# Three raw weight slots and five half slots in place of four and four, in a two-model float32 kernel

## The chip, the cores and the metric

The kernel runs on one core of a Trainium2 chip. The metric is the device time of one execution in microseconds (us), smaller is better. All inputs and outputs are float32. 256 tokens go through two models one after the other, and nearly all of the work is the product of these 256 rows with some 460 MB of weights, each of which is read once from HBM.

## What is computed

The reference, cut to the products and to what this change touches:

```python
# model 1, one layer, D = 2048, T = 256
mod = silu(c) @ w_ada + b_ada                     # w_ada: 2048 x 12288
sh1, sc1, g1, sh2, sc2, g2 = split(mod, 6)
h = rmsnorm(x, norm1_g) * (1 + sc1) + sh1
proj = h @ w_in                                   # 2048 x 5456
merged = [stick-breaking attention of 8 heads, top-64 sparse attention of 8 heads]
x = x + g1 * (merged @ w_out)                     # 2048 x 2048
h2 = rmsnorm(x, norm2_g) * (1 + sc2) + sh2
x = x + g2 * ((silu(gate) * val) @ w_down)        # [gate, val] = causal conv of h2 @ w_up, 2048 x 11008
x = rmsnorm(x, final_norm_g)
# model 2, two layers
proj = rmsnorm(x) @ w_in_2[l]                     # 2048 x 6726
# forgetting attention, latent attention (w_uq_2, w_ukv_2), differential attention
x = x + [three gated outputs] @ w_out_2[l]        # 2048 x 2048
out = rmsnorm(x, final_norm_g_2)
```

`mod` belongs to one row `c` only, so its weight w_ada (100 MB) is read for a product with one vector.

## The kernel before

**Products in three terms.** TensorE (PE) multiplies in a rounded float32 form. To keep float32 accuracy, every weight W is split into a rounded high part WHI and a rounded rest WLO = W − WHI, and every left side into HH and HLO. A product is HH·WHI + HLO·WHI + HH·WLO, three matmuls in place of one (`three_terms`, matmuls at L320 and L321; the loop of w_up has its own at L1657, L1659 and L1669).

**The ring of weights.** The weights pass through the kernel as 347 slots, numbered gs, in one fixed order: 44 slots of model 1's w_in (0 to 43), then w_out, w_up, w_down and model 2. A slot is two halves, q = 2gs and 2gs + 1. Four stations handle it:

- SyncE (SP) issues the load of the whole slot into RAWT, a ring of RAW slots of 8 KB in each partition (`slot_sp` at L571 for w_in and model 2, `chunk_sp` at L513 for w_up, `half_load` at L861 for w_out and w_down). It first waits until VectorE has finished the slot whose place it takes (`lo_done`, L499, L566, L860).
- ScalarE (ACT) makes the high part of a half: `hi`, a copy to the rounded type at L303, into WHI, a ring of HL halves of 4 KB. It waits for the load (`raw_in`) and until PE has used the half whose place it takes (`mm_done`, L301).
- VectorE (DVE) makes the rest: `lo`, a subtraction at L311, into WLO, a ring of HL halves likewise.
- PE waits for both parts, does its matmuls on the half and counts `mm_done`.

**The modulation vector beside it.** After its first four units, the vector `mod` is not made by PE but by DVE: multiply-adds of a 128x1024 piece of w_ada with a column of silu(c) (`ada_mac`, L397; the first of a unit is L394). This text calls each of them a mac, and numbers them m. Each needs a 512 KB load of w_ada (`ada_load`, L366) into a ring of four places, so the load of mac m waits until mac m − 4 is done (`ada_mac`). 69 macs stand beside slots 11 to 43, at the half that the list `MAC_AT` gives; on DVE they stand ahead of the `lo` of that half. 27 more stand beside w_out and after it.

**The order on SP.** SP issues all loads, of slots and of w_ada, in one written order, and an issue that waits holds up all behind it. The load of mac m stands right behind the load of the slot that `load_after` (L641) names, three slots beyond the one beside which mac m − 4 stands:

```python
return 11 if m < 4 else max(12, MAC_AT[m - 4] // 2 + 3)
```

With k the slot beside which mac m − 4 stands, the load of mac m is thus issued behind the load of slot k + 3. In slots 29 to 41, which the prediction comes to, there are two or three macs in each slot, 35 and two first ones of a unit in all.

Of the kernel before, what the change touches and what calls it, by code (L numbers as in the profile page):

```python
# [56 lines left out]
V_N1, V_SB, V_DS, V_N2, V_NG, V_MQ, V_MK, V_SL, V_FN, V_CB = 0, 16, 24, 32, 48, 80, 88, 92, 94, 110  # L57
V_W = V_CB + 4 * 2 * FT

RAW = 4  # L60
HL = 4
GR = 1024


# [29 lines left out]
def build_program(nc, x, c, positions, w_ada, b_ada, norm1_g, w_in, sb_norm_g, dsa_norm_g, w_out, norm2_g,  # L94
# [7 lines left out]
    with ctx:  # L102
        def sb(name, cols, dt=F32):
            return ctx.enter_context(nc.sbuf_tensor(name, [P, cols], dt))
# [9 lines left out]
        BIG = sb("BIG", 2 * W2)  # L114
        RAWT = sb("RAWT", RAW * 2 * GR)
        WHI, WLO = sb("WHI", HL * GR, F32R), sb("WLO", HL * GR, F32R)
        AD = sb("AD", 5 * 1024)
# [11 lines left out]
        def S(name):  # L129
            if name not in sems:  # L130
                sems[name] = ctx.enter_context(nc.semaphore(name))
            return sems[name]

        raw_in = [S(f"raw_in{i}") for i in range(RAW)]
        ada_in = [S(f"ada_in{i}") for i in range(4)]
# [39 lines left out]
        def ge(eng, sem, v):  # L175

            if isinstance(v, int) and v <= 0:
                return
            eng.wait_ge(sem, v)
# [82 lines left out]
        for l in range(2):  # L262
# [7 lines left out]
            g += 16  # L270
        uses, filled = [], [0] * RAW
        for gs in range(g):
            filled[gs % RAW] += 16 * loads.get(gs, 1)
            uses.append(filled[gs % RAW])

# [5 lines left out]
        def raw_slot(gs):  # L281
            return RAWT[:, (gs % RAW) * 2 * GR:(gs % RAW + 1) * 2 * GR]

# [12 lines left out]
        def hi(act, gs, reg, per_slot, j, size):  # L296

            q = 2 * gs + j
            if j == 0:
                act.wait_ge(raw_in[gs % RAW], reg * per_slot + uses[gs])  # L300
            ge(act, S("mm_done"), reg * 2 + (q - 3))  # L301
            r = raw_slot(gs)[:, j * size:(j + 1) * size]
            act.activation(WHI[:, (q % HL) * GR:(q % HL) * GR + size], r, ACT.Copy).then_inc(S("hi_done"), 1)  # L303

        def lo(dve, gs, reg, j, size):
# [3 lines left out]
            r = raw_slot(gs)[:, j * size:(j + 1) * size]  # L309
            h = WHI[:, (q % HL) * GR:(q % HL) * GR + size]  # L310
            dve.tensor_tensor(WLO[:, (q % HL) * GR:(q % HL) * GR + size], r, h.bitcast(F32), ALU.subtract)\  # L311
               .then_inc(S("lo_done"), 1)
# [39 lines left out]
        def ada_load(sp, u, kt):  # L352

            t = u * KT + kt
            if ada_head(u) or isinstance(u, int) and u == 4 and kt < 4:
                ge(sp, S("ada_pe"), t - (11 if ada_head(u) else 3))
            else:
                ge(sp, S("ada_mac"), ada_done(u, kt) - 3)
            if ada_head(u):
                src = wada_v[:, kt, 0:4096].rearrange("p (v n) -> p v n", v=2)[:, :, 512 * u:512 * u + 512]  # L360
                dst = ada_slot(u, kt).rearrange("p (v n) -> p v n", v=2)
            else:
                dst = ada_slot(u, kt)
                src = wada_v[:, kt, u * 1024:u * 1024 + 1024] if isinstance(u, int) else \
                    wada_v[:, kt, bass.ds(u * 1024, 1024)]
            sp.dma_start(dst, src).then_inc(head_in[t % 12] if ada_head(u) else ada_in[kt % 4], 16)  # L366
# [117 lines left out]
        def ada_kts(part, s8):  # L484


            if part == 3:
                return range(12 + s8, 13 + s8) if s8 < 4 else range(0)
            return range(4 * part + s8 // 2, 4 * part + s8 // 2 + s8 % 2)

        def slot_of(ph, it, par, s):
            gs, reg = ph.g0 + ph.spc * par + s, it * (2 * ph.spc)
            return (gs + reg, 0) if isinstance(it, int) else (gs, reg)

        def chunk_sp(sp, ph, it, par, n=None, ada=None, turned_by=0):
            n = n or ph.n
            for s in range(ph.spc):
                gs, reg = slot_of(ph, it, par, s)
                ge(sp, S("lo_done"), reg * 2 + 2 * (gs - 3))  # L499
                rows, s0 = min(4, ph.kts) * P, (s + turned_by) % 4  # L500
                src = ph.w[s0 * 4 * P:s0 * 4 * P + rows, :].rearrange("(k p) n -> p k n", p=P)
                rs, sem = raw_slot(gs), raw_in[gs % RAW]
                if not ph.gates:
                    cs = it * (2 * ph.n) + par * ph.n
                    sl = slice(cs, cs + n) if isinstance(cs, int) else bass.ds(cs, n)
                    dst = rs[:, 0:(rows // P) * n].rearrange("p (k n) -> p k n", n=n)
                    sp.dma_start(dst, src[:, :, sl]).then_inc(sem, 16)
                else:
                    dst = rs[:, 0:4 * n].rearrange("p (k v n) -> p k v n", v=2, n=n // 2)
                    for v in range(2):  # L510
                        cs = it * ph.n + (par * (ph.n // 2) + v * DFF)
                        sl = slice(cs, cs + n // 2) if isinstance(cs, int) else bass.ds(cs, n // 2)
                        sp.dma_start(dst[:, :, v, :], src[:, :, sl]).then_inc(sem, 16)  # L513
                if ada is not None:
                    for kt in ada_kts(ada[1], par * 4 + s):
                        ada_load(sp, ada[0], kt)

        def chunk_act(act, ph, it, par, n=None, before=None):
            for s in range(ph.spc):
                gs, reg = slot_of(ph, it, par, s)  # L520
                for j in range(2):
                    if before and 2 * s + j in before:
                        before[2 * s + j](act)
                    hi(act, gs, reg, 8 if ph.gates else 4, j, ph.kg * (n or ph.n))
# [38 lines left out]

        def slot_sp(sp, pc, gs, s):

            ge(sp, S("lo_done"), 2 * (gs - 3))  # L566
            kn, o = min(4, pc.kts), 0
            src = pc.w[s * 4 * P:(s * 4 + kn) * P, :].rearrange("(k p) n -> p k n", p=P)
            dst = raw_slot(gs)[:, 0:kn * pc.n].rearrange("p (k n) -> p k n", n=pc.n)
            for c0, n in pc.cols:  # L570
                sp.dma_start(dst[:, :, o:o + n], src[:, :, c0:c0 + n]).then_inc(raw_in[gs % RAW], 16)  # L571
                o += n

        def head_sp(sp, i):
            c, s = HEAD[i]
            slot_sp(sp, first_pieces[c], prod["w_in"].g0 + i, s)

        def head_hi(act, q):
            hi(act, prod["w_in"].g0 + q // 2, 0, 4, q % 2, 2 * 496)
# [4 lines left out]
        def head_pe(pe, q):  # L584
# [3 lines left out]
            for k in range(2):  # L588
                kt = 2 * gi + k
                o = (q % HL) * GR + k * n  # L590
                for h in range(2):
# [92 lines left out]
        def piece_sp(sp, pc, ahead):  # L684
            for s in range(pc.spc):
                if (pc.k, s) in ahead:
                    ahead[pc.k, s]()
                slot_sp(sp, pc, pc.g0 + s, s)

        def piece_act(act, pc, before):  # L690
            for gi in range(2 * pc.spc):
                for fn in before.get(gi, ()):
                    fn(act)
                hi(act, pc.g0 + gi // 2, 0, 4, gi % 2, pc.kg * pc.n)
# [7 lines left out]
        def piece_pe(pe, pc, after, stat=None):  # L702
            b, n = pc.cn % 2, pc.n
            hh, hl = (LATH, LATL) if pc.kts < 16 else (HHv, HLv)
            for gi in range(2 * pc.spc):
# [7 lines left out]
                for k in range(pc.kg):  # L713
                    kt, o = pc.kt0 + gi * pc.kg + k, (q % HL) * GR + k * n
                    for t in range(pc.tt):
# [141 lines left out]

        def half_load(sp, gs, j, src):
            if j == 0:
                ge(sp, S("lo_done"), 2 * (gs - 3))  # L860
            sp.dma_start(raw_slot(gs)[:, j * GR:(j + 1) * GR], src).then_inc(raw_in[gs % RAW], 16)  # L861

        def down_load(sp, i):
            half_load(sp, place["w_down"][0] + i // 2, i % 2, w_down[0][i * P:(i + 1) * P, 0:GR])

        def kout(eng, who, name, w, kts, src, tally, macs=None, wait=None, beside=None, second=None,
# [14 lines left out]
            for i in range(2 * kts):  # L881
# [6 lines left out]
                if who == "sp":  # L888
                    if i not in ahead:
                        half_load(eng, gs, j, w[kt * P:(kt + 1) * P, c * GR:(c + 1) * GR])  # L890
# [869 lines left out]
        def run_up(eng, who, prep, stat=None, tally=None):  # L1760

            def pair(it, pars, ada=None, stat=None, gate=False):
                for par in pars:
# [4 lines left out]
                    pc = None if first else (it * 2 + (par - 1))  # L1768
                    if who == "sp":
                        chunk_sp(eng, up, it, par, n, ada, 2 if n else 0)  # L1770
                    elif who == "pe":
                        if first:
# [1241 lines left out]
```

## Time and profile before

| | |
|---|---|
| median of three runs | 2075.75 us (2075.69 to 2077.24) |
| the profiled execution: its own time | 2075.17 us |
| the profiled execution: span of the trace | 2073.3 us |
| PE busy | 2033.4 us (98%) |
| PE weight load busy | 1842.6 us (89%) |
| DVE busy | 1401.1 us (68%) |
| ACT busy | 1008.6 us (49%) |
| moved by DMA | 462.98 MB, mean 223 GB/s |

The span is the time from the first to the last recorded instruction; 1.9 us of the execution's own time lie around it. Busy shares are means over the whole span, over stages with different limits: the 40 slices of the profile show DVE and DMA at nine tenths and more between 100 and 450 us, and at five to seven tenths afterwards. The chain of waits is followed back from the last instruction, and names for each stretch of the span the engine that set the pace there.

### The profile page before, as it was taken

To read this page: it belongs to the slowest core of one execution; us is meant where nothing else is said; L and a number is where in the kernel's file an instruction comes from. 1 tells how busy PE (TensorE), PEld (TensorE's weight loads), DVE (VectorE), ACT (ScalarE), POOL (GpSimd) and SP (SyncE) were. 2 spreads that over 40 slices of the span, in tenths; PEclk is the share of its full clock that TensorE was granted. 3 is DMA by queue.
4 is the path that set the end of the run, shared out by engine and by line. 5 is a ranking of instruction groups with operands and counts; after the bars stand their busy time and mean duration, and the time that the engine had idled before them with its cause. 6 is when DMAs were issued, how large, how long until landed. Compare 5 with 4: busy or idle time off the path is not lost.

```text
span 2073.3 us, 33943 instructions
## 1 busy us (share of the span) xinstructions
PE 2033.4 (98%) x13968; PEld 1842.6 (89%) x13968; DVE 1401.1 (68%) x2175; ACT 1008.6 (49%) x1498; POOL 131.2 (6%) x110
## 2 busy tenths in 40 slices
PE   6999999999999999999999999999999999999998
PEld 2679998879999999998888899999988999999986
DVE  2358999887777677656676576456576655565666
ACT  2334446545445445445555465444565545444554
POOL 0100000022000000000020102000001120000100
PEclk9999999999999999999999999999999999999999
DMA  9999798686777778557655456544555556445453
GB/s 362 387 389 334 249 395 320 235 306 204 238 240 240 244 235 265 185 158 270 193 183 203 155 179 205 174 163 144 173 192 179 167 154 218 166 163 175 163 198 127
DMA packets 267686, 462.98 MB, mean 223 GB/s; under 512 B 21638, under 2 KB 160268, under 8 KB 267020
## 3 DMA queue, kind: packets, MB, share of 16 engines
q1 hardware_dynamic: 265976, 460.12, 65.6%
q8 instruction: 111, 1.82, 0.4%
q10 hardware_dynamic: 1556, 0.68, 0.1%
q14 instruction: 43, 0.35, 0.0%
HBM read 458.62 MB, written 2.13 MB: 222 GB/s over the span
## 4 chain that ended last, share of the span: by engine, by line
PE 85%; DVE 7%; DMA 4%; ACT 2%; issue 1%; SPq 1%; POOL 0%; DVEq 0%; ACTq 0%; POOLq 0%
PE PS L321 35%; PE PS L320 20%; PE PS L1657 7%; PE PS L1669 7%; PE PS L1659 7%; DVE WLO L311 3%; DMA AD<-w_ada 2%; PE PS L1495 2%; DMA RAWT<-w_in 1%; DVE BIG L397 1%; DMA BIG<-w_ada 1%; ACT WHI L303 1%; PE PS L1318 1%; PE PS L1509 1%; PE PS L1521 1%
## 5 line engine op out<-in xcount | busy, mean ns | idle before, releaser
L311 DVE TENSOR_TENSOR WLO<-RAWT,WHI 128x1024 fp32r<-128x1024 f32 (+7 forms) x694 | 827.2, 1202 | 329.8 <-ACT WHI L303 329.1
L303 ACT ACTIVATE WHI<-RAWT 128x1024 fp32r<-128x1024 f32 (+7 forms) x694 | 693.1, 1015 | 380.6 <-PE PS L1669 190.8
L321 PE MATMUL PS<-WHI,HH 128*128 128x512 f32 (+5 forms) x1264 | 487.0, 385 | 1.5 <-POOL HLO L1343 0.7
L321 PE MATMUL PS<-WHI,HLO 128*128 128x512 f32 (+5 forms) x1264 | 479.3, 379 | 0.0
L321 PE MATMUL PS<-WLO,HH 128*128 128x512 f32 (+5 forms) x1264 | 326.4, 380 | 0.8 <-DVE WLO L311 0.8
L1657 PE MATMUL PS<-HH,WHI 128*128 128x256 f32 x1376 | 320.0, 278 | 0.3 <-ACT HH L1337 0.3
L1659 PE MATMUL PS<-HLO,WHI 128*128 128x256 f32 x1344 | 314.2, 277 | 0.0
L320 PE MATMUL PS<-HH,WHI 128*128 128x256 f32 x1280 | 308.6, 283 | 0.0
L320 PE MATMUL PS<-HLO,WHI 128*128 128x256 f32 x1280 | 302.7, 278 | 0.0
L321 PEld LDWEIGHTS PS<-WHI,HH 128*128 128x128 f32 x1264 | 237.5, 188 | 44.9 <-issue 6.2
L321 PEld LDWEIGHTS PS<-WLO,HH 128*128 128x128 f32 x1264 | 236.3, 188 | 40.0 <-DVE WLO L311 1.6
L321 PEld LDWEIGHTS PS<-WHI,HLO 128*128 128x128 f32 x1264 | 237.7, 188 | 36.8 <-issue 0.2
L1657 PEld LDWEIGHTS PS<-HH,WHI 128*128 128x128 f32 x1376 | 256.6, 188 | 1.4 <-issue 0.8
L1659 PEld LDWEIGHTS PS<-HLO,WHI 128*128 128x128 f32 x1344 | 252.5, 188 | 0.0
L320 PEld LDWEIGHTS PS<-HH,WHI 128*128 128x128 f32 x1280 | 241.1, 188 | 1.9 <-issue 1.7
L320 PEld LDWEIGHTS PS<-HLO,WHI 128*128 128x128 f32 x1280 | 241.2, 188 | 0.2
L1669 PE MATMUL PS<-HH,WLO 128*128 128x256 f32 x1376 | 185.3, 277 | 0.0
L320 PE MATMUL PS<-HH,WLO 128*128 128x256 f32 x1280 | 174.4, 279 | 1.6 <-DVE WLO L311 1.5
L1669 PEld LDWEIGHTS PS<-HH,WLO 128*128 128x128 f32 x1376 | 169.6, 188 | 0.0
L320 PEld LDWEIGHTS PS<-HH,WLO 128*128 128x128 f32 x1280 | 159.1, 188 | 2.6 <-DVE WLO L311 2.4
L1559 ACT ACTIVATE WK<-PS 128x384 f32<-128x384 f32 x40 | 19.7, 491 | 186.1 <-PE PS L1509 186.1
L397 DVE SCALAR_TENSOR_TENSOR AD<-AD,SM 128x1024 f32<-128x1024 f32 x71 | 91.8, 1293 | 6.7 <-DMA AD<-w_ada 6.0
(362 smaller groups left out, 1709.0 us busy)
## 6 DMA issues: line engine op xcount, KB each, us to landing
RAWT<-w_in SPq DMA_DIRECT2D x96, 1024.0 KB, 5.2
RAWT<-w_up SPq DMA_DIRECT2D x168, 512.0 KB, 4.8
AD<-w_ada SPq DMA_DIRECT2D x152, 512.0 KB, 6.5
RAWT<-w_out SPq DMA_DIRECT2D x96, 512.0 KB, 4.8
RAWT<-w_down SPq DMA_DIRECT2D x86, 512.0 KB, 4.5
BIG<-w_ada SPq DMA_DIRECT2D x40, 512.0 KB, 11.6
RAWT<-w_in SPq DMA_DIRECT2D x16, 832.0 KB, 4.5
RAWT<-w_in SPq DMA_DIRECT2D x16, 512.0 KB, 4.8
```

The lines of the kernel that those rows point to most:

```text
L303: act.activation(WHI[:, (q % HL) * GR:(q % HL) * GR + size], r, ACT.Copy).then_inc(S("hi_done"), 1)
L311: dve.tensor_tensor(WLO[:, (q % HL) * GR:(q % HL) * GR + size], r, h.bitcast(F32), ALU.subtract)\
L320: return pe.matmul(o, weight, feat, start=start, stop=stop) if stationary else \
L321: pe.matmul(o, feat, weight, start=start, stop=stop)
L397: dve.scalar_tensor_tensor(acc, w, CS[:, kt:kt + 1], acc, ALU.mult, ALU.add)\
L1318: mm = eng.transpose(pb[:, (2 * j + h) * P:(2 * j + h + 1) * P], src(j, h), ident)
L1495: mm = eng.matmul(blk(scores(both[k], m + k), hf), l, r, start=z == 0, stop=z == len(prs[0]) - 1)
L1509: mm = eng.transpose(bank(1)[:, z * P:(z + 1) * P], PR[b][:, z * P:(z + 1) * P], ident)
L1521: eng.matmul(o[:, 0:T], job["v"](0), pt[:, 0:T], start=True, stop=False)
L1657: pe.matmul(o, WHI[:, wt[k, t]], HHv[:, kt, :], start=gi + k == 0 and t % 2 == 0, stop=False)
L1659: pe.matmul(o, WHI[:, wt[k, t]], HLv[:, kt, :], start=False, stop=False)
L1669: mm = pe.matmul(ffn_tile(par, t), WLO[:, wt[k, t]], HHv[:, kt, :], start=False, stop=gi + k == 8 and t % 2 == 1)
```

## The change

Two constants change, and five waits that were written with the number of places in them are now written by the constants. RAWT becomes three slots, 24 KB in each partition in place of 32, and WHI and WLO become five halves each, 40 KB together in place of 32; the sum stays.

```diff
-RAW = 4
-HL = 4
+RAW = 3
+HL = 5
...
             if j == 0:
                 act.wait_ge(raw_in[gs % RAW], reg * per_slot + uses[gs])
-            ge(act, S("mm_done"), reg * 2 + (q - 3))
+            ge(act, S("mm_done"), reg * 2 + (q - (HL - 1)))
...
-                ge(sp, S("lo_done"), reg * 2 + 2 * (gs - 3))
+                ge(sp, S("lo_done"), reg * 2 + 2 * (gs - (RAW - 1)))
```

The second of these lines stands in `chunk_sp`, and the same edit in `slot_sp` and `half_load`. The load of slot gs used to wait for `lo` of slot gs − 4, and now waits for `lo` of slot gs − 3. The `hi` of half q used to wait until PE was done with half q − 4, and now until it is done with half q − 5. `load_after` and all other orders stay.

No engine's instructions move. On ACT only the waits differ; the piece below is its first difference, at the head of model 1's w_in, with slots 1 to 3:

```order
 L303 ACTIVATE WHI<-RAWT 128x992 [waits raw_in1]
 L303 ACTIVATE WHI<-RAWT 128x992
-L303 ACTIVATE WHI<-RAWT 128x992 [waits mm_done,raw_in2]
+L303 ACTIVATE WHI<-RAWT 128x992 [waits raw_in2]
 L303 ACTIVATE WHI<-RAWT 128x992 [waits mm_done]
```

The first half that waits for PE is the sixth in place of the fifth. On SP the rows are the same in both, beside the slots in which most macs stand; of the change:

```order
L571 DMA RAWT<-w_in 128x4x512 [waits lo_done]
L366 DMA AD<-w_ada 128x1024 [waits ada_mac] x3
L571 DMA RAWT<-w_in 128x4x512 [waits lo_done]
L366 DMA AD<-w_ada 128x1024 [waits ada_mac] x2
L571 DMA RAWT<-w_in 128x4x512 [waits lo_done]
```

What moved is the count for which the first row of each group waits: two halves more.

## Rows read from the trace of the kernel before

**Rows 1.** The page: busy time by engine, and the chain of waits by engine.

```profile
PE 2033.4 (98%) x13968; PEld 1842.6 (89%) x13968; DVE 1401.1 (68%) x2175; ACT 1008.6 (49%) x1498; POOL 131.2 (6%) x110
...
PE 85%; DVE 7%; DMA 4%; ACT 2%; issue 1%; SPq 1%; POOL 0%; DVEq 0%; ACTq 0%; POOLq 0%
```

**Rows 2.** Windows: stretch, us, busy us of each engine, granted clock, DMA share, GB/s.

```profile
131.00:180.00 49.00, 48.51 (x252) 43.64 (x253) 42.02 (x50) 24.53 (x35) 0.44 (x1) 1.00 1.03 390
244.20:329.60 85.40, 83.45 (x585) 75.65 (x584) 83.42 (x128) 37.04 (x70) 0.00 (x0) 1.00 0.99 370
465.00:2073.00 1608.00, 1595.73 (x11129) 1490.17 (x11129) 1054.54 (x1616) 803.88 (x1208) 106.68 (x90) 1.00 0.59 192
```

**Rows 3.** Lines of DVE, 244.21 to 329.6 us: busy us, mean ns, idle before.

```profile
L311 DVE TENSOR_TENSOR WLO<-RAWT,WHI 128x1024 fp32r<-128x1024 f32 x26 | 31.5, 1211 | 0.0
L397 DVE SCALAR_TENSOR_TENSOR BIG<-AD,SM,BIG 128x1024 f32<-128x1024 f32 x20 | 25.6, 1279 | 0.5
L397 DVE SCALAR_TENSOR_TENSOR AD<-AD,SM 128x1024 f32<-128x1024 f32 x15 | 19.2, 1279 | 1.4 <-DMA AD<-w_ada 1.0
```

**Rows 4.** Waits of SP, 224 to 345 us: total us, times, longest.

```profile
SPq L366 <- DVE BIG L397: 46.7, 26, 3.4
SPq L571 <- DVE WLO L311: 24.5, 15, 4.9
```

**Rows 5.** Timeline of SP, loads of slots 34 and 35: start us, us.

```profile
258.50 0.38 SPq L571 DMA_DIRECT2D RAWT<-w_in  x1
259.70 4.72 SPq L366 DMA_DIRECT2D AD<-w_ada  x3
265.77 0.38 SPq L571 DMA_DIRECT2D RAWT<-w_in  x1
```

**Rows 6.** Timeline of DVE, slot 31's macs and second half; last half of slot 43.

```profile
261.38 2.68 DVE L397 SCALAR_TENSOR_TENSOR AD<-AD,SM 128x1024 f32<-128x1024 f32 x2 [0.52 <-DMA AD<-w_ada]
...
264.53 1.22 DVE L311 TENSOR_TENSOR WLO<-RAWT,WHI 128x1024 fp32r<-128x1024 f32 x1
...
340.29 1.22 DVE L311 TENSOR_TENSOR WLO<-RAWT,WHI 128x1024 fp32r<-128x1024 f32 x1
```

**Rows 7.** DMA issues from 224, 190 and 258 us: KB each, median us to landing.

```profile
RAWT<-w_in SPq DMA_DIRECT2D x1, 1024.0 KB, 5.1
...
AD<-w_ada SPq DMA_DIRECT2D x1, 512.0 KB, 3.2
...
RAWT<-w_in SPq DMA_DIRECT2D x1, 1024.0 KB, 9.1
```

**Rows 8.** Timeline of SP, slots 20 and 21.

```profile
167.28 4.98 SPq L366 DMA_DIRECT2D AD<-w_ada  x3
172.94 0.38 SPq L571 DMA_DIRECT2D RAWT<-w_in  x1
```

**Rows 9.** Timeline of DVE, macs at slots 17 and 18.

```profile
170.62 1.28 DVE L397 SCALAR_TENSOR_TENSOR AD<-AD,SM 128x1024 f32<-128x1024 f32 x1 [0.98 <-DMA AD<-w_ada]
...
175.88 1.28 DVE L397 SCALAR_TENSOR_TENSOR AD<-AD,SM 128x1024 f32<-128x1024 f32 x1 [1.78 <-DMA AD<-w_ada]
```

**Rows 10.** Chain of waits, 177 to 196 us: start us, us, engine and line.

```profile
177.21 5.01 PE PS L321 x24
...
190.32 5.65 PE PS L320 x48
```

**Rows 11.** Timeline of PE: its use of a low part, in slot 31 and slot 43.

```profile
265.80 1.21 PE L320 MATMUL PS<-HH,WLO 128*128 128x256 f32 x8
...
346.02 1.08 PE L321 MATMUL PS<-WLO,HH 128*128 128x512 f32 x4
```

**Rows 12.** The page: PE's matmuls on low parts, idle time before them.

```profile
L321 PE MATMUL PS<-WLO,HH 128*128 128x512 f32 (+5 forms) x1264 | 326.4, 380 | 0.8 <-DVE WLO L311 0.8
...
L320 PE MATMUL PS<-HH,WLO 128*128 128x256 f32 x1280 | 174.4, 279 | 1.6 <-DVE WLO L311 1.5
```

**Rows 13.** The page: loads of w_up, and us to landing.

```profile
RAWT<-w_up SPq DMA_DIRECT2D x168, 512.0 KB, 4.8
```

More of the change, by code:

```diff
@@ L564, in slot_sp @@
         def slot_sp(sp, pc, gs, s):
-            ge(sp, S("lo_done"), 2 * (gs - 3))
+            ge(sp, S("lo_done"), 2 * (gs - (RAW - 1)))
             kn, o = min(4, pc.kts), 0
@@ L859, in half_load @@
             if j == 0:
-                ge(sp, S("lo_done"), 2 * (gs - 3))
+                ge(sp, S("lo_done"), 2 * (gs - (RAW - 1)))
             sp.dma_start(raw_slot(gs)[:, j * GR:(j + 1) * GR], src).then_inc(raw_in[gs % RAW], 16)
```

## Prediction

> **What bounds the kernel now.** Read first the page's busy times and its chain of waits [rows 1]: PE is busy 98% of the span and holds 85% of the chain, DVE holds 7% and DMA 4%. So the question is where the chain is not PE's, and whether the change touches that place. The windows [rows 2] answer it. After 465 us PE works 1595.73 of 1608.00 us and the DMA share is 0.59: nothing but PE counts there. From 244.2 to 329.6 us, slots 29 to 41, three things are full at once: DVE 83.42 of 85.40 us, the DMA queue 0.99, PE 83.45. A window before it, 131 to 180 us, has the DMA share at 1.03 and DVE at 42.02 of 49.00. The lines of DVE [rows 3] say what fills it in slots 29 to 41: 26 `lo` (31.5 us) and 35 macs (25.6 + 19.2 us), and it already waited 1.0 us for loads of w_ada. So loads arrive there with nothing to spare. The granted clock is 1.00 in all three windows; the clock plays no part.
>
> **How a load of w_ada gets onto the queue.** In the waits of SP [rows 4], SP spends 46.7 us waiting for one form of the macs (a ring place of AD) and 24.5 us for `lo` (a ring place of RAWT). The timeline [rows 5] gives the pattern: the load of slot 34 goes out at 258.50, three loads of w_ada follow from 259.70 over 4.72 us, each as its mac ends, then the load of slot 35 at 265.77. That 265.77 is the end of the second half of slot 31: its `lo` began at 264.53 and took 1.22 [rows 6]. Thus before, the loads freed by the macs of slot k go out during slot k.
>
> **The change, part by part.**
>
> *RAW 4 to 3.* The load of slot k + 3 now waits for the end of slot k, call it E(k), and not for E(k − 1). Behind it on SP are the loads of w_ada whose places the macs of slot k freed. They used to leave one by one during slot k; now SP stands at the slot's load until E(k), and all leave together, behind 1024 KB. Who waits for them is DVE: with four places, the last mac or two of slot k + 1 needs the first or second of these loads, and `lo` of that half, then E(k + 1), come after it. So the slots get a period of their own: load, mac, `lo`, next load.
>
> Its price: a 1024 KB slot issued into a short queue landed 5.1 us after issue [rows 7]. A 512 KB load behind it comes 512 KB / 390 GB/s [rows 2] = 1.35 us later: the first load of w_ada 6.45 us after E(k), the second 7.8. From there the mac takes 1.28 [rows 3], `lo` 1.2, and some 0.3 goes to small softmax instructions between them (DVE's 83.42 less 31.5, 25.6 and 19.2 is 7.1 us in 13 slots, about half of it behind the wait). A slot whose last mac needs the first load then lasts 9.2 us, one that needs the second 10.55. By `MAC_AT`, slots 29, 35, 36, 38, 39 and 41 are of the first kind, 30 to 34, 37 and 40 of the second: 6 × 9.2 + 7 × 10.55 = 129.1 us against 85.4. **+43.7 us.** The queue does not stretch it: a batch of at most 2.5 MB needs 6.7 us at 390 GB/s, less than the period.
>
> Bounds: if w_ada landed as fast as when it is alone, 3.2 us [rows 7], behind a slot that takes its 2.7 us of transfer, it would be 5.9 and 7.3, 0.5 us per slot less: −7. If batches stayed as late as in the full queue of before, where the slot took 9.1 us [rows 7], each slot could grow by up to 2.3 us more when half of that delay remains: +30. I take the short queue, since the wait itself empties it: a load is issued only when DVE has used up the ones before.
>
> The Trainium skill, "DMA: Bandwidth & Descriptors", section "Anatomy of one DMA — SWDGE (gpsimd) path", fits one transfer as 2.0 us plus its bytes at 436 GB/s. That gives 4.4 us for the slot, 5.6 and 6.8 for the loads behind it, an estimate 0.9 us per slot lower, some 12 us less in all. Its 3.2 us for 512 KB alone is the row's 3.2 [rows 7]; its 4.4 is below the row's 5.1, and the row decides.
>
> *The same in slots 16 to 18.* The third load of the run that starts at 167.28 serves the mac at 175.88, which already waited 1.78 us for it [rows 8, 9]. Now it goes out behind the load of slot 20, at E(17), which is the 172.94 of [rows 8] plus about 2 us, since the mac at 170.62 [rows 9] is itself behind slot 19's load. 175 + 6.45 = 181.3: 5.4 us late. From 177.21 on the chain is PE's own matmuls, which begin as that mac's `lo` ends [rows 10], so it stays: **+5.4** (0, if the thinner queue lands everything in time, to +9, if both delays add in full). In slots 19 to 28 `MAC_AT` has one mac per slot or fewer, so that four places are four slots ahead; nothing there. Before slot 15 the queue is the bound (1.03): a load issued 3 us later finds 3 us less in front of it; nothing.
>
> *Cushion.* PE is not tied to DVE at the end of slot 43: DVE's `lo` ended at 341.51 [rows 6], PE's matmuls on that low part at 347.1 [rows 11], 5.6 us later. When DVE sets the pace, as in slot 31 (265.75 to 267.01, rows 6 and 11), the lag is 1.3. The difference is absorbed first: **−4.3**.
>
> *HL 4 to 5.* ACT and DVE may stand one half further ahead of PE. It is worth something only where PE waits for a part. PE's matmuls on low parts waited 0.8 and 1.5 us for DVE in the whole execution [rows 12]: **−2.3**, between 0 and −12.3, which is all that PE is idle after 465 us [rows 2].
>
> *RAW elsewhere.* After 465 us loads land in 4.8 us [rows 13], and PE takes 5.6 us for a slot (1608 us [rows 2] for the 287 slots behind w_in's 44 and w_out's 16). With three slots a load still goes out about two slots of PE's work, 11 us, ahead. The loads of w_ada there serve one mac to every two slots, so four ring places are some 45 us, against a delay of 5.6. Beside w_out the macs stand behind `lo`, which gives their loads two halves more; 0 to +5, taken as 0.
>
> Sum against the profiled execution: 2075.17 + 43.7 + 5.4 − 4.3 − 2.3 = 2117.7 us. The median of the runs lies 0.6 us above that execution, so **2118.3 us**, 2.0% slower. A measurement of this kernel can tell about 0.2%, 4 us, from no change.
>
> **Rivals.**
>
> 1. *Faster, 2068 us.* The place is PE's waits for the parts of a half: the fifth half gives back the 2.3 us of [rows 12] and a few of the other idle 12.3 us [rows 2], some 8 us, and the third slot costs nothing because the loads of w_ada arrive in time. The point from which it decides: the loads would have to land within some 3 us of E(k), about the 3.2 us of one load alone [rows 7], without the slot in front. Against: the slot is in front on the same queue.
> 2. *No change, 2075.8 us.* The stretch is PE's after all: PE is as busy there as DVE (83.45 and 83.42 us), and later starts of loads fall into slack. For it stands the 98% of [rows 1]. Against: DVE itself must stretch by half, and the cushion is only 4.3 us. The Trainium skill, "Perfetto Trace Analysis", section "Identifying the Most-Contended Engine", takes the engine with the highest true utilization as the one that decides, with weight loads for PE; 89% against DVE's 68% [rows 1] would give this case. The window [rows 2], with DVE at 83.42 of 85.40 us, speaks against it.
> 3. *Half as much, 2096 us.* DVE's waits and the queue's own waits overlap: batches also free the queue, so that slot loads land sooner and every second slot escapes. 22 us of the 43.7 remain. The 5.1 us was taken with a queue that was short already, which is against it.
> 4. *More, 2146 us.* Batches stay as late as in the full queue: the +30 above, rounded down by the cushion.
>
> **How the numbers follow.** Forecast 0.70, rival 1 0.03, rival 2 0.05, rival 3 0.12, rival 4 0.10. The range for 8 in 10: the forecast's own bounds are 2118.3 − 7 − 5.4 = 2106 below (with the far end of HL's term 2096, but the three ends hardly fall together) and 2118.3 + 3.6 + 5 = 2127 above. I extend them upward to rival 4, and downward part of the way to rival 3: 2100 to 2146. Rivals 1 and 2 are left out, and half of 3. Faster by over 0.2%: 0.03; within: 0.05; slower: 0.92.
>
> **What would show it.** In the new trace, DVE's wait for loads of w_ada grows from 1.0 us [rows 3] to some 40 in slots 29 to 41; SP's wait at slot loads for `lo` grows and its wait for macs all but goes; on SP, the loads of w_ada follow the slot's load in a burst of about 1.5 us; the DMA share of the stretch falls from 0.99 to about 0.66 (85.4 / 129.1); slot ends come every 9.2 to 10.6 us. After 465 us the duration stays within 3 us of before. It is wrong if the loads in a burst land within 4 us of E(k), if PE and not DVE ends the slots, or if the time is lost after 465 us.

## The result, and the profile after

The changed kernel takes 2145.43 us (median of 5 runs, 2143.38 to 2146.68), against 2075.75 us before: ratio 1.0328, 95% interval 1.0317 to 1.0339. It is 3.3% slower. The forecast was 2118.3 us, 2.0% slower, in a range of 2100 to 2146 us: the sign came out, and the mechanism of the largest term did. The result is 27 us above the forecast and 0.6 us inside the upper end of the range; some 20 us of the loss stood in no term of the sum.

The page of the changed kernel, the lines that answer to [rows 1]:

```profile
span 2143.6 us, 33942 instructions
...
PE 2056.2 (96%) x13968; PEld 1854.9 (87%) x13968; DVE 1399.7 (65%) x2175; ACT 1002.8 (47%) x1498; POOL 132.3 (6%) x110
...
PE 73%; DMA 11%; DVE 9%; issue 3%; ACT 2%; SPq 1%; POOL 0%; DVEq 0%; ACTq 0%
```

The work is the same; DVE's busy time differs by 1.4 us. What is new is waiting: DMA holds 11% of the chain in place of 4%, PE 73% in place of 85%. PE's 13968 matmuls also took 22.8 us more of busy time; the last section comes back to that. The span grew by 70.3 us.

The windows answer to [rows 2] (stretch, us, busy us by engine, granted clock, DMA share, GB/s); the first is slots 29 to 41:

```profile
251.40:380.50 129.10, 101.15 (x608) 87.52 (x606) 84.41 (x128) 39.37 (x73) 0.00 (x0) 0.91 0.69 255
...
540.00:2142.00 1602.00, 1588.16 (x11043) 1480.84 (x11041) 1037.90 (x1598) 793.15 (x1198) 103.17 (x88) 1.00 0.59 192
```

Slots 29 to 41 took 129.10 us where they took 85.40 [rows 2]. DVE did the same 128 instructions, and the DMA share fell from 0.99 to 0.69. The last 1602 us look like the 1608 of before, with PE busy but for some 14 us.

DVE's lines in that stretch, which answer to [rows 3] (busy us, mean ns, idle before):

```profile
L311 DVE TENSOR_TENSOR WLO<-RAWT,WHI 128x1024 fp32r<-128x1024 f32 x26 | 31.6, 1215 | 0.0
L397 DVE SCALAR_TENSOR_TENSOR BIG<-AD,SM,BIG 128x1024 f32<-128x1024 f32 x20 | 25.7, 1283 | 26.0 <-DMA AD<-w_ada 25.6
L397 DVE SCALAR_TENSOR_TENSOR AD<-AD,SM 128x1024 f32<-128x1024 f32 x15 | 19.2, 1282 | 18.6 <-DMA AD<-w_ada 18.2
```

The waits of SP in the same stretch (total us, times, longest), against [rows 4]; the first line is from before, 244.2 to 329.6 us:

```profile
SPq L571 <- DVE WLO L311: 12.9, 12, 1.3
...
SPq L571 <- DVE WLO L311: 104.0, 13, 9.1
SPq L366 <- DVE BIG L397: 6.5, 7, 5.0
SPq L366 <- DVE AD L397: 1.5, 6, 0.3
```

Before, SP stood mostly at loads of w_ada, waiting for macs. Now it stands at 13 slot loads, one in each slot, 8 us each. DVE's waits for w_ada went from 1.0 us to 25.6 + 18.2 = 43.8.

One batch in full. SP's timeline at the end of slot 31, the load of slot 34 and what follows it, against [rows 5]:

```profile
281.55 0.38 SPq L571 DMA_DIRECT2D RAWT<-w_in  x1
281.97 1.76 SPq L366 DMA_DIRECT2D AD<-w_ada  x3
```

The DMA issues of the windows 281 to 282 and 282 to 282.3 us (KB each, us from issue to landing; the second row is the first load of w_ada):

```profile
RAWT<-w_in SPq DMA_DIRECT2D x1, 1024.0 KB, 5.0
AD<-w_ada SPq DMA_DIRECT2D x1, 512.0 KB, 5.9
```

DVE's timeline in slot 32:

```profile
287.85 2.67 DVE L397 SCALAR_TENSOR_TENSOR AD<-AD,SM 128x1024 f32<-128x1024 f32 x2 [3.66 <-DMA AD<-w_ada]
290.44 0.16 DVE L1570 RECIPROCAL SM<-SM 128x2 f32<-128x2 f32 x1
290.52 1.20 DVE L311 TENSOR_TENSOR WLO<-RAWT,WHI 128x1024 fp32r<-128x1024 f32 x1
```

The slot's load landed 5.0 us after issue, the first load of w_ada at 281.97 + 5.9 = 287.87, 6.3 us after E(31), and DVE began its two macs in that moment. The `lo` ended at 291.72, and at 291.75 SP issued the next slot's load. That is the loop of the forecast, with 6.3 for 6.45 us.

**Where the 70.3 us lie.** From the counts of `mm_done` in each trace one reads when PE finished each slot. The difference to before, and by how much it grew in each stage, for all kernels run (us, from the profiled executions):

| stage (slots) | after | RAW 3, HL 4 | order only | early beside w_in | early, w_out too | all early | all early, HL 4 | all early, slot 44 first | before, slot 44 first |
|---|---|---|---|---|---|---|---|---|---|
| 0 to 18 | +7.2 | +8.3 | +11.0 | 0.0 | −0.3 | −0.2 | −0.1 | −0.3 | +0.3 |
| 19 to 28 | 0.0 | 0.0 | 0.0 | 0.0 | 0.0 | 0.0 | 0.0 | 0.0 | 0.0 |
| 29 to 41 | +39.3 | +41.0 | +39.9 | −0.3 | −0.1 | −0.4 | +0.4 | −0.2 | +0.1 |
| 42 to 44 | +3.6 | +3.2 | +4.5 | 0.0 | +2.8 | +0.5 | +2.4 | 0.0 | 0.0 |
| 45 to 59, w_out | +7.2 | +7.6 | 0.0 | +7.4 | 0.0 | 0.0 | 0.0 | 0.0 | 0.0 |
| 60, first of w_up | +6.5 | +4.9 | 0.0 | +5.5 | +0.5 | +1.0 | +1.0 | +0.6 | −0.1 |
| 61 to 149 | 0.0 | −0.5 | 0.0 | 0.0 | −0.2 | +0.1 | 0.0 | −1.0 | −0.4 |
| 150, w_down | +4.3 | +1.8 | 0.0 | +3.9 | +2.1 | 0.0 | +0.2 | 0.0 | 0.0 |
| 151 to 343 | +0.1 | 0.0 | 0.0 | 0.0 | 0.0 | +0.1 | +0.1 | 0.0 | 0.0 |
| 344 to 346, the end | +2.2 | +2.2 | 0.0 | +2.2 | +2.2 | 0.0 | 0.0 | 0.0 | 0.0 |

The losses stand in five places in the first 540 us and in two later ones; there is nothing else in 2.1 ms. In DVE's own count, slots 29 to 41 grew by 43.7 us; PE took 4.4 of that out of its distance to DVE.

The places that were not in the sum show the same thing on the SP queue. Beside w_out, SP issues a half's load, a load of w_ada, a half, a load, all within 1.8 us, at the end of slot 55:

```profile
491.72 0.33 SPq L861 DMA_DIRECT2D RAWT<-w_out  x1
492.10 0.43 SPq L366 DMA_DIRECT2D AD<-w_ada  x1
492.57 0.43 SPq L861 DMA_DIRECT2D RAWT<-w_out  x1
493.05 0.43 SPq L366 DMA_DIRECT2D AD<-w_ada  x1
```

and DVE waits for the first of them at 499.58, 7.9 us after the batch began (DVE's timeline):

```profile
469.91 1.28 DVE L397 SCALAR_TENSOR_TENSOR AD<-AD,SM 128x1024 f32<-128x1024 f32 x1 [3.45 <-DMA AD<-w_ada]
...
499.58 1.28 DVE L397 SCALAR_TENSOR_TENSOR AD<-AD,SM 128x1024 f32<-128x1024 f32 x1 [2.67 <-DMA AD<-w_ada]
```

At the very end, the small load of the last norm's weight stands behind the last slot's load. SP issued that norm load at 2109.60 in place of 2035.09 us, 74.5 later where the rest of the kernel stood 68 later, and DVE's order has an instruction that needs it ahead of the last slots' `lo` (DVE's timeline of the changed kernel):

```profile
2117.43 0.69 DVE L1153 TENSOR_TENSOR X<-X,WK 128x512 f32<-128x512 f32 x1 [6.97 <-DMA WK<-final_norm_g]
```

Before, that wait was 0.29 us.

### The profile page after: what moved, and what is told of

Its sections match the earlier page's. It is cut to its first block, busy times and chain, and to the rows that moved or that the text cites. A ratio compares the mean times of both kernels' runs of the same rounds, so it can differ in the third digit from the quotient of the medians.

```text
span 2143.6 us, 33942 instructions
## 1 busy us (share of the span) xinstructions
PE 2056.2 (96%) x13968; PEld 1854.9 (87%) x13968; DVE 1399.7 (65%) x2175; ACT 1002.8 (47%) x1498; POOL 132.3 (6%) x110
## 4 chain that ended last, share of the span: by engine, by line
PE 73%; DMA 11%; DVE 9%; issue 3%; ACT 2%; SPq 1%; POOL 0%; DVEq 0%; ACTq 0%
PE PS L321 28%; PE PS L320 18%; DMA AD<-w_ada 8%; PE PS L1657 7%; PE PS L1669 7%; PE PS L1659 7%; DVE WLO L311 4%; PE PS L1495 1%; DMA BIG<-w_ada 1%; DVE AD L397 1%; ACT WHI L303 1%; DMA RAWT<-w_in 1%; DVE BIG L397 1%; PE PS L1318 1%; SPq L366 1%
## 5 line engine op out<-in xcount | busy, mean ns | idle before, releaser
L303 ACT ACTIVATE WHI<-RAWT 128x1024 fp32r<-128x1024 f32 (+7 forms) x694 | 685.8, 1014 | 314.3 <-PE PS L1669 141.5
L321 PE MATMUL PS<-WLO,HH 128*128 128x512 f32 (+5 forms) x1264 | 331.1, 384 | 20.9 <-DVE WLO L311 20.8
```

Of the source, the lines that this page charges most:

```text
L321: pe.matmul(o, feat, weight, start=start, stop=stop)
```

## The experiments

Theory: the time is lost because SP issues in order, so that small loads stand behind a slot load that is now held until E(k). The rivals: that the ring of three is too short for the weights themselves, and that the fifth half matters.

**Three slots alone.** From the changed kernel:

```diff
-HL = 5
+HL = 4
```

> The changed kernel with four half slots instead of five: three raw slots alone. Theory A (the fifth half is worth nothing, the whole loss comes from the loads that stand behind a held slot load): the same as the changed kernel, 2145 us within 4 us, and PE's time between slots 65 and 149 and between slots 151 and 343 the same within 1 us. Theory B (the prediction's term for the fifth half, 2.3 us, up to 12): slower than the changed kernel, 2148 to 2157 us. Theory C (the fifth half lets ACT's copies disturb the rest): faster, below 2141 us.

Measured: 2145.6 us (4 runs, 2143.8 to 2148.17), ratio to before 1.0334, interval 1.0319 to 1.035. The changed kernel has 2145.43. The two medians lie 0.2 us apart, as Theory A has it, and PE's time in the late stages differs by 0.5 us and 0.0. Four runs tell the two kernels apart to some 3 us only, so this run does not exclude a worth of 2.3 us; it shows that RAW alone brings the loss, to within that.

**The order alone.** From the kernel before, with its four slots and four halves:

```diff
-            return 11 if m < 4 else max(12, MAC_AT[m - 4] // 2 + 3)
+            return 11 if m < 4 else max(12, MAC_AT[m - 4] // 2 + 4)
```

> The kernel before, four raw slots and four halves, with nothing changed but that the load of mac m stands behind the load of slot k + 4 instead of k + 3, so that it goes out at E(k) behind 1024 KB, as in the changed kernel, while the ring keeps its four slots. Theory A (the order of SP's queue costs the time): in slots 17, 18 and 29 to 41 the same steps as in the changed kernel, +7.7 and +39 to +44 us, and what the cushion gives back, +3: 2122 to 2130 us. Theory B (the depth of the ring of raw slots costs it, since weights start one slot later): no change, 2072 to 2080 us.

Measured: 2129.0 us (4 runs), ratio 1.0253, interval 1.0236 to 1.027. The window of its slots 29 to 41, from the end of slot 28's `lo` to the end of slot 41's (columns as above):

```profile
255.17:382.35 127.18, 99.40 (x592) 87.08 (x592) 84.33 (x128) 37.22 (x70) 0.00 (x0) 0.88 0.69 253
```

DVE's waits in that stretch:

```profile
DVE BIG L397 <- DMA AD<-w_ada: 22.2, 7, 4.0
DVE AD L397 <- DMA AD<-w_ada: 19.8, 6, 4.0
```

With a ring of four and weights that start as early as ever, the stretch has nearly the duration (127.2 against 129.1), the DMA share and the waits (42.0 against 43.8) of the changed kernel, and nothing is lost after slot 44. So the place of the w_ada loads in SP's queue is enough to cause the loss beside w_in. One part came out larger than expected: 11.0 us up to slot 18 in place of 7.7. DVE's `lo` of slot 18 ended 9.3 us later than before, against 6.1 in the changed kernel; why is not shown.

**The order put right, with three slots.** From the changed kernel:

```diff
-            return 11 if m < 4 else max(12, MAC_AT[m - 4] // 2 + 3)
+            return 11 if m < 4 else max(12, MAC_AT[m - 4] // 2 + 2)
```

> The changed kernel (three raw slots, five halves) with the load of mac m behind the load of slot k + 2, so that it goes out as its ring place comes free; beside w_out nothing is changed. Theory A: the steps of slots 17, 18, 29 to 41 and 44 go, 50 us together; those beside w_out (+13.8), at slot 150 (+4.3) and at the end (+2.1) stay: 2092 to 2100 us. Theory B (a ring of three is too short for the weights themselves while the queue is full): little or nothing comes back, 2115 to 2145 us.

Measured: 2095.38 us (4 runs), ratio 1.0093, interval 1.0078 to 1.0108. SP's timeline, and a window about slots 29 to 41:

```profile
262.67 1.74 SPq L366 DMA_DIRECT2D AD<-w_ada  x2
265.77 0.38 SPq L571 DMA_DIRECT2D RAWT<-w_in  x1
266.96 4.38 SPq L366 DMA_DIRECT2D AD<-w_ada  x3
```

```profile
244.00:330.00 86.00, 84.01 (x589) 76.23 (x589) 84.55 (x129) 37.03 (x70) 0.00 (x0) 1.00 1.00 376
```

The loads of w_ada again go out one by one as macs end, the queue is full, and 50 us are back. Three slots are enough for the weights even at a DMA share of 1.00.

**The same beside w_out.** In addition:

```diff
-            at = [3] * 4 + [min(t + 7, 31) for t in MAC_OUT]
+            at = [3] * 4 + [min(t + 5, 31) for t in MAC_OUT]
```

> As the run with the loads of w_ada earlier beside w_in, and beside w_out too the loads of w_ada stand two halves earlier on SP (five halves behind the mac that frees the place, not seven). Theory A (beside w_out too the order costs the time): 13.8 us less than without it, 2079 to 2086 us. Theory B (beside w_out it is the later landing of the weights themselves, for which ACT waits in slots 52 to 63): within 4 us of the run without it, 2090 to 2100 us.

Measured: 2081.95 us (10 runs), ratio 1.0026, interval 1.0016 to 1.0035: 13.4 us less. DVE's waits from 345 to 470 us, without and with this edit; first the run without:

```profile
DVE AD L397 <- DMA AD<-w_ada: 7.9, 5, 2.9
...
DVE BIG L397 <- DMA AD<-w_ada: 2.7, 2, 1.4
```

With the edit, waits for w_ada are not among them; the longest total is DVE's wait for ACT:

```profile
DVE WLO L311 <- ACT WHI L303: 9.9, 4, 3.4
```

The steps beside w_out and at slot 60 fell from 12.9 to 0.5 us. That is Theory A again: beside w_out too it was the order.

**The rest.** In addition, the round trip of the second gate row goes behind slot 148's load, and the last norm's weight ahead of slot 346's:

```diff
-            for i in range(4):
+            for i in range(2):
                 down_load(sp, i)
             sp.wait_ge(S("ada_red"), 12)
             gate_row_out(sp, "sp", 1)
             for half in range(2):
                 gate_row_in(sp, 1, half, GROW2[half])
+            for i in range(2, 4):
+                down_load(sp, i)
...
+            def final_in(sp, kt):
+                if kt == 13:
...
-                kout(sp, "sp", f"w_out_2{l}", w_out_2[l], 16, None, ty)
+                kout(sp, "sp", f"w_out_2{l}", w_out_2[l], 16, None, ty, beside=final_in if l else None)
```

> Three raw slots and five halves, loads of w_ada earlier beside w_in and w_out as in the run before, and two more small loads moved ahead of a held slot load: the round trip of the second gate row stands behind the load of slot 148 instead of slot 149, and the last norm's weight ahead of the last slot's load instead of behind it. Theory A (all of the loss was small loads behind held slot loads): the steps at slot 150 (2.1 to 4.3) and at the end (2.2) go, 4 to 6 us less than without the two moves, 2074 to 2079 us, no different from the kernel before. Theory B (three slots are too few for slots 148 to 151 and the end themselves): within 2 us of the run without them, 2080 to 2083 us.

Measured: 2077.11 us (11 runs), ratio 1.0005, interval 0.9996 to 1.0014. The steps at slot 150 and at the end are gone. With the loads in the right places, the two changed rings together cost nothing that these runs can show.

**The same with four halves.** The one line HL = 4 again.

> The same with four halves. Theory A (the fifth half is worth nothing even where no load is late): within 2 us of the run with five. Theory B (its worth was hidden under the late loads): 2.3 us or more slower than with five, 2076 to 2083 us.

Measured: 2079.03 us (11 runs), ratio 1.0011, interval 1.0002 to 1.002. The medians lie 1.9 us apart, and the means of eleven runs each 2.0 us, with a standard error of 0.5: the kernel with five halves is faster, by some 1 to 3 us. Theory A's 2 us are just kept, but the fifth half is not worth nothing, and where its worth lies is open. In the profiled executions nearly all of PE's difference stands at slots 29 to 44, +0.8 and +1.9 us, with 0.2 after slot 60, where three quarters of the time lie; and a step of +2.8 us at slots 42 to 44 stands also in a run with five halves (early, w_out too). So that three slots cost nothing above may hold only together with the fifth half.

**Slot 44 ahead of the first gate row.** One more thing stood out: in the run with the edit beside w_out, PE lost 2.8 us at slot 44, whose load landed 2.9 us later, behind a round trip on SP.

```diff
             block1_input(sp, "sp", None)
+            for i in range(2):
+                half_load(sp, place["w_out"][0], i, w_out[0][W_OUT_ORDER[i] * P:(W_OUT_ORDER[i] + 1) * P, 0:GR])
             gate_row_out(sp, "sp", 0)
```

`kout` leaves these two loads out. It was tried on the run with all loads early and on the kernel before.

> The run with all loads early and five halves, and the load of slot 44, the first of w_out, ahead of the round trip of the first gate row on SP (5 to 7 us). Slot 44 lands late in all kernels so far, and PE's step there went with its landing (2.9 us later, 2.8 us of PE). Theory A (slot 44's landing sets PE's time there): 3 to 4.5 us less than without it, 2070 to 2075 us. Theory B (the softmax work on ACT and DVE ahead of slot 44 sets it): within 1.5 us of it.

> The kernel before with that one move, the load of slot 44 ahead of the first gate row's round trip. Theory A: 3 to 4.5 us faster than before, 2071 to 2073 us. Theory B: within 1.5 us of before.

Measured: 2075.7 us (11 runs), ratio 1.0000, interval 0.9991 to 1.0009, and 2074.77 us (11 runs), ratio 0.9991, interval 0.9982 to 0.9999. Theory A gave 3 to 4.5 us, and fails. The load went out 3.4 us earlier in the second (332.3 for 335.7 us), but its second half landed only 1.6 us earlier, since the queue still held loads of w_ada, and PE's step at slot 44 is 0.0. A late landing costs there; an earlier one gives nothing. The second is 1.6 us faster than before in the medians, and its interval just leaves out no change; its profile does not show where that comes from. No version was found that beats the kernel before by more than 0.1% in the medians.

## Why the prediction was right, and where it was not

- **What bounds slots 29 to 41, and the +43.7 us: the mechanism right, the sum right to a tenth with some luck.** 129.1 us were forecast and 129.10 came; the slot's load landed at 5.0 (5.1), w_ada at 6.3 (6.45). Single slots fit less well, and their errors cancel: by SP's issues at 261.50 and 270.99 us slot 30 took 9.5 us (forecast 10.55), by those at 321.86 and 332.38 slot 36 took 10.5 (9.2). The order alone gave nearly the same loss with four slots, and putting the order right removed it with three. Both directions show the cause.
- **Slots 16 to 18, +5.4: the wait right, the clock left out, +7.2.** E(17) was 175.73 (forecast 175), and the mac at 175.88 came at 181.98, 6.1 us late. PE's matmuls on the low part of that half began at 178.86 before, 0.7 us after `lo` had ended, and at 184.32 now: 5.5 us late. The other 1.7 us are the clock: from there to the end of the slot PE took 5.1 us in place of 3.4, at a granted clock of 0.67. The prediction had said that the clock plays no part.
- **Cushion, −4.3: right in place, then given back.** PE took 4.4 us out of the distance within slots 29 to 41, and lost 3.6 again in slots 42 to 44. DVE's own work there was 50.0 us late from slot 44 on, and PE with it. The step that failed is to count a cushion as won without looking at the next point where DVE and PE meet.
- **HL, −2.3: neither found where it was looked for nor refuted.** With late loads the medians differ by 0.2 us, which four runs cannot tell from 2.3. Without late loads five halves are 2.0 us faster, but the term was taken from PE's waits in the whole execution, and after slot 60 the profiles differ by 0.2 us.
- **Beside w_out, "0 to +5, taken as 0": the step that failed, 13.7 us.** That sentence relied on the macs standing behind `lo`, which leaves the loads two halves more. No row was read from this stretch. It was as full before as slots 29 to 41, DVE busy for 12.00 of 12.00 us at a DMA share of 1.00 (a window of the kernel before):

```profile
399.00:411.00 12.00, 12.00 (x54) 9.86 (x53) 12.00 (x14) 5.20 (x7) 0.00 (x0) 1.00 1.00 371
```

A slot brings 2 MB there. When the batch at 491.72 went out, the last load of the batch before, issued at 485.97, was still under way: it landed 8.4 us after its issue. So the first w_ada of the new batch came after 7.9 us, and the two halves were not enough. The edit that only moves these loads got 13.4 us back. Half of the loss shows only at slot 60, whose load stands behind the last four loads of w_ada and landed at 514.91, after ACT had waited 6.49 us for it (3.58 before). DVE's `lo` waits for that copy on ACT, and normalization work of the next stage stands behind it on DVE.
- **After 465 us, "within 3 us": 6.5 us came.** The prediction had named time lost there as a sign that it is wrong. The gate row at slot 150 (+4.3) and the last norm's weight (+2.2) are two more small loads behind held slot loads. The forecast followed only loads of w_ada along SP's queue, and not each small load that the slot loads stand in front of.
- **Three readings of the prediction are wrong.** The mac at 175.88 was served by the first load of the run at 167.28, not by the third: that load landed 8.6 us after its issue. The matmuls at 177.21 do not begin as that mac's `lo` ends, which is at 178.17. And half of the delay between 9.1 and 5.1 us is 2.0 us a slot, not 2.3, so the upper bound is +26 in place of +30. (In the change itself four waits were rewritten, not five. Slots 29 to 41 hold 34 macs besides the two first ones; the 35th row of the window belongs to slot 42.)

Added up, the misses are 13.7 us beside w_out, 6.5 after it, 3.5 of the cushion, 2.3 of HL and 1.8 at slot 18, 27.8 us in all. The forecast missed the median by 27.1, since it had added 0.6 us between the profiled execution and the median.

That the result lies in the range at all is luck. The upper end was rival 4's 2146 us, by late landings in slots 29 to 41; its number came out, its mechanism did not, and with 2.0 us a slot it would have been 2144 at most.

## What to carry to other kernels

A ring that gets one place shorter moves the moment of each load's issue, and with it everything that stands behind that load on the same queue; list every small load on the queue, in all stages, before calling the rest of the kernel untouched. A position in a queue that was written for one depth ("three slots beyond") is a function of that depth: change both together, and three slots do here, to 0.1%, what four did. A cushion between two engines is spent only until they next meet.

## What the runs showed that was not expected

A stall of PE can cost more than its own length. In the trace before, the granted clock is 1.00 from 50 to 2060 us. In the changed kernel it falls behind several of PE's waits to the lower of its two levels, 1.2 GHz, for a while. At slot 18 PE had waited 4.58 us for `lo`. PE's timeline, the same matmuls before and after, four on a low part and the next one:

```profile
178.86 0.96 PE L321 MATMUL PS<-WLO,HH 128*128 128x448 f32 x4
179.66 0.36 PE L321 MATMUL PS<-WHI,HH 128*128 128x448 f32 x1
...
184.32 1.30 PE L321 MATMUL PS<-WLO,HH 128*128 128x448 f32 x4 [4.58 <-DVE WLO L311]
185.42 0.57 PE L321 MATMUL PS<-WHI,HH 128*128 128x448 f32 x1
```

The windows behind four stalls of the changed kernel, at slots 18, 53, 60 and 150 (granted clock in the third column from the right):

```profile
184.30:189.40 5.10, 5.08 (x18) 4.32 (x18) 4.96 (x8) 0.00 (x0) 0.00 (x0) 0.67 0.44 143
475.00:478.60 3.60, 3.09 (x7) 2.48 (x8) 3.60 (x3) 1.07 (x2) 3.60 (x2) 0.53 0.17 69
526.30:533.20 6.90, 6.39 (x29) 5.88 (x29) 5.16 (x11) 4.84 (x8) 0.00 (x0) 0.51 0.01 2
1024.60:1028.10 3.50, 3.50 (x11) 2.69 (x9) 3.50 (x6) 2.86 (x6) 0.00 (x0) 0.51 0.33 98
```

At slot 18 this is the 1.7 us above. At slot 60 PE's first matmul behind the stall stands 61.4 us later than before (526.52 for 465.16) and the end of the slot 63.8 us later, so 2.4 of the 6.5 us were lost behind the stall. At slot 150 PE waited 2.38 us and lost 4.3. Together some 6 of the 70.3 us stand at the lower clock behind a wait, an estimate from these differences.

It costs nothing where another engine is on the path. Most of PE's 22.8 us more of busy time stand in slots 29 to 41, where the granted clock was 0.91: 101.15 in place of 83.45 us, for 608 matmuls in place of 585. PE still ended slot 41 only 1.3 us behind DVE's `lo`. In slot 53 the clock fell behind a wait of 3.77 us; but DVE was later still, its next `lo` ended at 479.94 us, and PE lost there the 5.3 us that DVE had fallen back since slot 50.
